# Mixing's tail re-ordered: seven weight splits on GpSimd, the convolution's transposes ahead of the latent heads

### What does this kernel compute?

```python
proj = x @ w_in[l]
(sc_b, sc_c, sc_h, m_cq, m_ckv, m_kr, cf_a, cf_g, sw_q, sw_k, sw_v) = jnp.split(proj, pts, axis=-1)
y_sc = short_conv_mixer(sc_b, sc_c, sc_h, sc_conv_w[l])             # 3 taps
y_mla = mla_attention(m_cq, m_ckv, m_kr, positions, ...)            # latent heads, 4
y_cf = conformer_conv(cf_a, cf_g, cf_dw_w[l], cf_dw_b[l], cf_ln_g[l], cf_ln_b[l])  # 31 taps, layer norm, silu
y_sw = swa_sink_attention(sw_q, sw_k, sw_v, swa_sinks[l], slopes)   # windowed heads, 4
mix = jnp.concatenate([y_sc, y_mla, y_cf, y_sw], axis=-1)
mix = rms_norm_2(mix by heads of 64, mix_norm_g[l])
h = layer_norm(ALPHA * x + mix @ w_out[l], ln1_g[l], ln1_b[l])
x = layer_norm(ALPHA * h + peer_ffn(h, ...), ln2_g[l], ln2_b[l])    # 128 gathered table rows a token
```

### What was edited?

VectorE's list of splits loses chunks 18 to 24 and keeps 25; GpSimd splits those seven after the rotation of the keys and ahead of the row stage. The convolution's transposes (`cvT`) move on TensorE and ScalarE from behind the first output projection to between the latent heads' second and third key transposes. The root for the convolution's layer norm moves on ScalarE ahead of the latent heads' exponentials, followed by a one-element exponential. On VectorE the statistics for it come directly behind the windowed heads' squares, the normalization is done before the windowed heads' low part, and the squares of the latent heads are taken ahead of the wait for the silu.

```diff
-DVE_LOW = (0, *range(6, N2_QUERY), *(N2_QUERY + 2 * h + k for h in HEADS_ON_DVE for k in range(2)))
+DVE_LOW = (0, *range(6, N2_MIX), N2_QUERY - 1, *(N2_QUERY + 2 * h + k for h in HEADS_ON_DVE for k in range(2)))
...
-    p += [(f"kT{h}", "act", 0) for h in range(AH)]
+    p += [(n, "act", 0) for n in ("kT0", "kT1", "cvT", "kT2", "kT3")]
     p += [(f"ms{h}", "dve", 0) for h in range(AH)]
-    p += [(n, "act", 0) for n in ("cvT", "pT0", "pT1", "pT2")] + [("mTw", "dve", 0), ("pT3", "act", 0)]
+    p += [(n, "act", 0) for n in ("pT0", "pT1", "pT2")] + [("mTw", "dve", 0), ("pT3", "act", 0)]
...
# TensorE
-                for h in range(AH):
+                def keys_turned(h):
...
+                keys_turned(0)
+                keys_turned(1)
                 b = open_bank(pe, B, "cvT")
                 pe.wait_ge(conv_ready, 2)
...
+                keys_turned(2)
+                keys_turned(3)
+                for h in range(AH):
+                    after_emptied(pe, B, f"kT{h}")
+                    scores(f"ms{h}", lambda t: (qkT[0:QK, h, 0, t * P:(t + 1) * P], qkT[0:QK, h, 1, :]))
+                pe.wait_ge(sc_ready, 1)
+                mix_out(0, SC)
                 attend(AH, "pT", lambda s, h: vtok[:, s, h, :], acc[3], {2: lambda: mix_transposes("mTw", SW, 1)})
...
# GpSimd
                 rotate()
+                for c in range(N2_MIX, N2_QUERY - 1):
+                    low_part(c, c, RAW2, PAIR2, N2_NARROW)
                 fetch_rows()
...
# ScalarE
                 keys_turned(1)
+                empty(B, w, "cvT", flat(cvt))
                 after_emptied(act, B, "scr")
                 mix_high(None, SC)
                 keys_turned(2)
                 keys_turned(3)
                 root(1, std_x2[:, :, 12:16], ss_x2[:, :, 12:16], 1.0 / 64, eps2)
+                root(2, std_l, mv[:, :, 1], 1.0, eps2)
+                A(tried[1], eps2[:, 0:1], ACT.Exp)
                 exps(AH)
                 exps(AH + 1)
-                empty(B, w, "cvT", flat(cvt))
...
-                root(2, std_l, mv[:, :, 1], 1.0, eps2)
                 A(tried[1], eps2[:, 0:1], ACT.Silu)
...
# VectorE
-                low_part(18)
                 dve.wait_ge(out_full, 1)
                 attended(acc[1], 0, SW)
+                dve.wait_ge(rope_ready, 1)
+                squares(SW, sq3)
+                step.settle()
+                dve.sem_inc(ms_ready, 1)
+                after_emptied(dve, B, "cvT")
...
                 dve.sem_inc(ms_ready, 1)
                 mix_low(None, SC)
-                dve.wait_ge(rope_ready, 1)
-                mean_squares(SW, 1, sq3)
                 for k in range(AH, 2 * AH):
                     biased(k)
                 normed_groups(SW, 1, 2)
-                low_part(19)
-                after_emptied(dve, B, "cvT")
...
-                low_part(20)
-                mix_low("mTw", SW)
-                low_part(21)
                 dve.wait_ge(std_ready, 3)
...
                 dve.sem_inc(cfg_ready, 1)
+                mix_low("mTw", SW)
...
                 attended(acc[3], AH, MLA)
+                both = sq2.rearrange("p (t c) -> p t c", t=TT)
+                squares(MLA, both[:, :, 0:256])
                 dve.wait_ge(cfmix_ready, 1)
-                mean_squares(MLA, 2, sq2.rearrange("p (t c) -> p t c", t=TT))
+                squares(CF, both[:, :, 256:512])
+                step.settle()
+                dve.sem_inc(ms_ready, 1)
                 normed_groups(MLA, 2, 4)
-                low_part(22)
-                low_part(23)
                 mix_low("mTc", CF)
                 mix_low("mTm", MLA)
-                low_part(24)
                 low_part(25)
```

More of the change, by code:

```diff
@@ L2311, in biased, with squares @@
                     ins.then_inc(negmax_ready, 1)
-                def mean_squares(g, n, scratch):
+                def squares(g, scratch):
                     for t in range(TT):
-                        x = mix2[:, t, g * 256:(g + n) * 256]
+                        x = mix2[:, t, g * 256:(g + 1) * 256]
                         step(V.tensor_tensor(scratch[:, t, :], x, x, ALU.mult))
@@ L2319, in mean_squares @@
                     for t in range(TT):
-                        step(V.tensor_reduce(ss_x2[:, t, 4 * g:4 * (g + n)], grouped(scratch[:, t, :], 4 * n), AX_X, ALU.add))
-                    step.settle()
-                    dve.sem_inc(ms_ready, 1)
+                        step(V.tensor_reduce(ss_x2[:, t, 4 * g:4 * (g + 1)], grouped(scratch[:, t, :], 4), AX_X, ALU.add))
                 def attended(sums, k, g):
@@ L2452, in block2 @@
                 V.tensor_tensor(scy, scy, b.rearrange("p (k t) -> p k t", k=2), ALU.mult).then_inc(emptied["dve"], 1)
-                low_part(18)
                 dve.wait_ge(out_full, 1)
                 attended(acc[1], 0, SW)
-                mix_low(None, SC)
                 dve.wait_ge(rope_ready, 1)
-                mean_squares(SW, 1, sq3)
-                for k in range(AH, 2 * AH):
-                    biased(k)
-                normed_groups(SW, 1, 2)
-                low_part(19)
+                squares(SW, sq3)
+                step.settle()
+                dve.sem_inc(ms_ready, 1)
                 after_emptied(dve, B, "cvT")
@@ L2472, in block2 @@
                 dve.sem_inc(ms_ready, 1)
-                low_part(20)
-                mix_low("mTw", SW)
-                low_part(21)
+                mix_low(None, SC)
+                for k in range(AH, 2 * AH):
+                    biased(k)
+                normed_groups(SW, 1, 2)
                 dve.wait_ge(std_ready, 3)
```

### Where does the old version spend its time?

The page is one execution under the profiler, slowest core; times in us unless marked ns, Lnnn a source line. Parts: engine busy times, 40 slices in busy tenths (PEclk is TensorE's granted clock), DMA queues, the critical chain, the costliest instruction groups (busy, mean ns, idle before and its releaser), DMA issues.

```text
span 2218.5 us, 26832 instructions
## 1 busy us (share of the span) xinstructions
PE 1923.7 (87%) x8560; PEld 1263.7 (57%) x8560; DVE 1418.0 (64%) x3211; ACT 946.4 (43%) x2288; POOL 1180.6 (53%) x799
## 2 busy tenths in 40 slices
PE   8999999999999889888777777898898887777876
PEld 7889998889989755443223232397554442232322
DVE  7443228542127888776777766578887777767665
ACT  6644436644446643433334333356434333333332
POOL 6759876759883145676344444131465664444441
PEclk9999999999999999999999999999999999999999
DMA  5536655536656499999999999774999999999997
GB/s 190 159 112 193 195 172 167 161 115 200 187 166 241 152 394 420 421 422 421 422 421 422 421 422 421 311 251 145 387 420 421 421 421 422 421 422 421 422 422 301
DMA packets 119146, 700.17 MB, mean 316 GB/s; under 512 B 14464, under 2 KB 14464, under 8 KB 52992
## 3 DMA queue, kind: packets, MB, share of 16 engines
q0 software_dynamic: 73728, 536.90, 58.3%
q1 hardware_dynamic: 44752, 161.95, 22.8%
q10 hardware_dynamic: 560, 0.01, 0.0%
HBM read 697.77 MB, written 1.05 MB: 315 GB/s over the span
## 4 chain that ended last, share of the span: by engine, by line
PE 44%; DMA 38%; DVE 8%; ACT 3%; POOL 3%; issue 3%; SPq 0%; DVEq 0%; POOLq 0%; ACTq 0%
PE ps L717 43%; DMA arena<-in_table,arena 21%; DMA late_row<-in_table,arena 13%; DMA row_sb<-in_table,arena 3%; DVE arena L2649 2%; POOL arena L1457 1%; POOL late_row L1457 1%; DVE late_row L2649 1%; POOL w_split L1369 1%; ACT diag L1840 1%; DMA raw<-in_stream 1%; DVE w_split L2264 1%; DVE arena L2286 1%; ACT w_split L1498 0%; ACT arena L1834 0%
## 5 line engine op out<-in xcount | busy, mean ns | idle before, releaser
L1369 POOL TENSOR_TENSOR w_split<-raw,w_split 128x1024 fp32r<-128x1024 f32 x224 | 548.4, 2462 | 300.8 <-ACT w_split L1498 160.8
L717 PE MATMUL ps<-late_row,diag 128*128 128x512 f32 x984 | 465.2, 613 | 117.8 <-ACT diag L1840 117.8
L717 PE MATMUL ps<-hT_both,w_split 128*128 128x256 f32 (+2 forms) x3968 | 506.8, 287 | 18.4 <-DVE hT_both L2349 17.6
L717 PEld LDWEIGHTS ps<-hT_both,w_split 128*128 128x128 f32 (+1 forms) x3968 | 490.5, 192 | 37.8 <-issue 28.3
L717 PE MATMUL ps<-arena,diag 128*128 128x512 f32 x904 | 422.7, 607 | 97.0 <-ACT diag L1840 97.0
L1457 POOL DMA_INDIRECT late_row<-in_table,arena x246 | 272.4, 1107 | 315.4 <-PE ps L717 273.4
L2649 DVE CUSTOM_DVE_ANT_0 late_row<-late_row,x_res 128x1024 f32<-128x1024 f32 x246 | 307.4, 1253 | 153.5 <-DMA late_row<-in_table,arena 149.8
L1457 POOL DMA_INDIRECT arena<-in_table,arena x226 | 259.2, 1147 | 274.7 <-PE ps L717 225.9
L717 PEld LDWEIGHTS ps<-late_row,diag 128*128 128x128 f32 x984 | 182.7, 194 | 384.5 <-ACT diag L1840 194.6
L2649 DVE CUSTOM_DVE_ANT_0 arena<-arena,x_res 128x1024 f32<-128x1024 f32 x226 | 286.0, 1275 | 150.3 <-DMA arena<-in_table,arena 148.4
L1498 ACT ACTIVATE w_split<-raw 128x1024 fp32r<-128x1024 f32 x260 | 272.5, 1057 | 195.5 <-DMA raw<-in_stream 176.0
(11 more groups left out here) (300 smaller groups left out, 1716.4 us busy)
## 6 DMA issues: line engine op xcount, KB each, us to landing
raw<-in_stream SPq DMA_DIRECT2D x266, 512.0 KB, 4.1
distances<-in_stream SPq DMA_DIRECT2D x14, 512.0 KB, 4.2
row_sb<-in_row SPq DMA_DIRECT2D x2, 2048.0 KB, 12.5
late_row<-in_table,arena POOLq DMA_INDIRECT x246, 30.0
arena<-in_table,arena POOLq DMA_INDIRECT x226, 26.6
arena<-in_sub SPq DMA_DIRECT2D x2, 1024.0 KB, 7.6
arena<-in_stream SPq DMA_DIRECT2D x4, 512.0 KB, 4.6
late_row<-in_stream SPq DMA_DIRECT2D x4, 512.0 KB, 4.0
```

Source lines behind the costliest of these rows:

```text
L717: ins = nc.tensor.matmul(o, lhsT, rhs, start=start, stop=stop)
L1369: pool.tensor_tensor(w_lo[pair], raws_at[RAW_HOME[at] if narrow == N2_NARROW else at % raws], w_hi[pair].bitcast(F32), ALU.subtract).then_ ...
```

### What were the times without the change?

| what | value |
|---|---|
| median of 3 runs | 2222.03 us (2220.1 to 2222.71) |
| span of the profiled execution | 2218.5 us |
| PE busy | 1923.7 us (87%) |
| DVE busy | 1418.0 us (64%) |
| POOL busy | 1180.6 us (53%) |
| ACT busy | 946.4 us (43%) |
| chain that ended last | PE 44%, DMA 38%, DVE 8%, ACT 3%, POOL 3% |

### What did the forecast say?

The prediction took VectorE to bound the mixing tail, with TensorE following. Per layer, 4.5 us lost less 2.5 us gained, times two layers, made 4 us: 2226 us, between 2216 and 2231.

### What happened to the run time?

Slower: a run takes 0.74% more time than it did.

The change takes 2238.36 us (2236.04 to 2241.12, 4 runs) against 2221.53 us before (2220.10 to 2222.71, 4 runs). The ratio is 1.0074, with a 95% interval of 1.0062 to 1.0087: slower by 16.8 us.

A forecast was written before the change was run, and what follows sets the result against it.

The forecast's parts named there:

- VectorE is the engine everything waits for.: In the mixing tail VectorE is what all other engines wait for, and TensorE follows it; no size given.
- If each split slips into a gap there and stops VectorE for most of 2.4 us, about 4.5 us are lost a layer.: GpSimd's splits of chunks 18 and 19, ready during VectorE's convolution, stop it there: about 4.5 us lost a layer.
- The change takes both waits away ... worth about 2.5 us a layer.: TensorE's waits, 1.89 us for latent heads' sums and 0.60 us before the last 48 matmuls, go: 2.5 us a layer.
- The moved split and the sums read earlier ... about cancel.: In the tail, the moved split and the earlier sums change places on VectorE, for about no net effect.

### Why was the prediction right about the side and wrong about the size?

The main cause of the outcome: GpSimd's splits shut VectorE out while VectorE is the engine that the tail waits for. With two further splits on GpSimd whose results no matmul reads, and all the rest of the work as in the new order, the time rose by 13.4 us, from 2222.07 to 2235.44 us. The move of the splits without the new order cost 20.3 us (2242.35 against 2222.01 us), the new order without the move nothing within 2 us (2222.07 us).

- *"VectorE is the engine everything waits for."* Right: the two unread splits stopped VectorE for 4.3 us in the convolution, and the latent heads' first exponential came 6.4 us later than in the new order alone (82.00 us behind the layer's opening instead of 75.56, first layers), the layer's end 6.1 us later (112.23 instead of 106.10).
- *"If each split slips into a gap there and stops VectorE for most of 2.4 us, about 4.5 us are lost a layer."* Right in the mechanism and in the length of the stop: the two operations beside the splits of chunks 18 and 19 took 2.54 and 2.43 us instead of about 0.31 each, and the chain behind them was 4.29 us late. As a price it was too small: the two unread splits cost 13.4 us, 6.7 us a layer.
- *"The change takes both waits away ... worth about 2.5 us a layer."* This is the step that failed. The first wait, for the latent heads' sums, did go: from their first exponential to the reading of the sums the second layer took 8.1 us, 11.4 before, and that was gained (10.5 with the new order alone, 11.0 with the moved splits alone). At the second, where VectorE's own two splits of 2.36 us were to fall away, GpSimd's splits of chunks 22 and 23 stopped the normalization of the groups (4.63 us instead of 1.30), and the last transposes lost 3.7 us again. Chunks 20 and 21 stopped the squares (2.15 us instead of 0.76). The forecast let only chunks 18 and 19 collide and took the later ones for free. With 18 and 19 given back to VectorE the kernel still took 2233.55 us, 12.0 us above the kernel before. So a layer of the change lost 8.4 to 8.8 us and not 2.
- *"The moved split and the sums read earlier ... about cancel."* No run tests this term by itself. The new order with all splits on VectorE took as long as the kernel before, but it holds part of the step above, too.
- A term that was left out: TensorE's clock. TensorE had nothing to do for 4.44 us behind the stop, and then the clock read 0.50 of 2.4 GHz, where the kernel before shows 1.00. The stretch from the short convolution's second tap to its scaling took 9.18 us in the change and 7.02 us before; that is how the delay grew from 4.29 to 6.45 us. The new order alone has no stop, and its stretch took 7.03 us in the layer where the clock read 1.00 and 8.05 us in the layer where it fell to 0.50 on the way. So the clock alone can cost 1.0 us there; that the rest of the growth of 2.2 us is the clock's, too, is read from the trace and not shown by a run. Nor does a low clock prove a stop.
- *The range, 2216 to 2231 us,* has its upper end 9 us above the kernel before, as much as 4.5 us a layer in two layers with no gain at all. The later splits and the slow clock had no place in it, so it ended below what happened, 2238.36 us. That the change is slower was right, and had been given a chance of 0.42.

The Trainium skill, "SBUF — State Buffer", section "SBUF: two separate sides", says of the shared port pair that whichever engine starts first has it for the whole instruction, and names on VectorE's side operations in a 2-port mode or with two SBUF inputs. This case agrees on the lock: one split held off one operation for its length, and operations that read PSUM took their usual 0.69 and 0.75 us beside a split. On who starts first it agrees where the starts lie clearly apart: with chunks 18 and 19 given back, a split of VectorE that started 0.07 us ahead of one of GpSimd took its usual 1.22 us, and GpSimd's took 3.37 us instead of 2.46. The multiplications of the first tap lost although the profile has the first of them start 0.02 us ahead of the split. Whether they ran in a 2-port mode no trace shows.

### What carries over to other kernels?

Work that moves from VectorE to GpSimd is off VectorE's list, not out of its way: each 2.4 us operation on SBUF can stop VectorE for as long, twice the 1.2 us that it saved there. Before moving some, look in the timeline at what VectorE does when the moved operation becomes ready; here it was free beside operations with an operand in PSUM, beside the statistics of the layer norm behind the mixing (0.69 us) and in idle time. With several such operations all of them have to be placed: without the first two, the next ones still cost 12.0 us. Split a change of order from a change of engine: here the first was neutral within 2 us and the second alone lost 20.3 us.

### What did the runs show of the hardware that was not expected?

An operation with a single large SBUF input can be stopped, too, but not every one is. Multiplications of 256 elements a partition by one value a partition took 2.54 and 2.43 us beside a split, 0.62 us for both without. The statistics of the layer norm behind the mixing, also with one SBUF input, took 0.69 us in the middle of two splits:

```profile
1554.58 4.76 POOL L1374 TENSOR_TENSOR w_split<-raw,w_split 128x1024 fp32r<-128x1024 f32 x2 [4.69 <-DVE w_split L2272]
...
1555.38 0.69 DVE L2367 BATCH_NORM_STATS2 arena<-arena 128x6 f32<-128x512 f32 x1
```

And with two splits queued the engines took turns, one split, one operation: two short operations of VectorE in a row paid for two whole splits. In the kernel before, a run of 18 taps on VectorE kept a GpSimd operation out to its end instead (5.89 us); what decides between the two is not shown.
